# A hybrid decoder layer on eight cores: states requested sooner, output weights later, the output projection behind the first of two evictions, gate projections exchanged, the last output in halves

## The chip, the cores and the metric

The program runs on all 8 cores of one Trainium2 chip, the same code on each, with a data-parallel split: each core takes one prompt of 2048 tokens and 16 of the 128 sample sequences. The cores do not exchange data. The metric is the device time of the slowest core in microseconds (us).

## The reference

One inference step of a 1-layer decoder with two parallel groups of heads, then a feed-forward part with a short convolution. Cut to what matters:

```python
h = _rmsnorm(x, w_norm1)
proj = h @ w_in                                   # 1024 -> 4096
qa, fa, ia, ga, qb, kb, vb, gb = split(proj)      # 8 x 512
f = lb + (1.0 - lb) * sigmoid(fa)                 # 4 heads of 128
oa, s_a_new = _hgrn2_chunked(qa, 1.0 - f, log(f), ia, s_a)
oa = _rmsnorm(oa, norm_a) * silu(ga)              # per head
qr, kr = _rope(qb, pos), _rope(kb, pos) * 128 ** -0.5
ob, s_b_new = _retention_chunked(qr, kr, vb, s_b, log_gamma)
ob = _groupnorm(ob, norm_b) * silu(gb)            # per head
x = x + concat(oa, ob) @ w_out
h = _rmsnorm(x, w_norm2)
up = h @ w_up                                     # 1024 -> 2 x 2816
c = conv_b + sum(ext[:, j:j + nt] * conv_w[j] for j in range(3))   # causal, over positions
u, g = split(c)
x = x + (silu(g) * u) @ w_down
y = _rmsnorm(x, w_norm_f)
```

Both recurrences carry a 128 x 128 state per head. It starts at zero for a prompt and is read from memory (state_hgrn, state_ret) for each of the sample sequences of 8 tokens; new states and the last two rows of `up` are outputs too.

## The kernel before

A core has 17 tiles of 128 tokens: 16 of its prompt and one, tile 16, with its 16 sample sequences. Each engine runs a program written out by hand (`sync`, `pool`, `tensor`, `scalar`, `vector`); the order on each engine is the order of the calls, and semaphores tie them. A name such as `a_ogT` is a semaphore that ScalarE raises; `d_` is VectorE's, `t_` TensorE's (PE), `p_` GpSimd's, `l_` that of a load.

**Loads.** GpSimd's queue brings the weights and casts them from float32 to bf16 on the way: first w_in in eight blocks of 512 columns, in the order FA, QA, RQ, RK, VA, VB, GA, GB (`load_win`), then the two halves of w_out (line 595). Sync's queue brings x tiles (`load_x`, line 398), rope tables and the sample states (`load_sin`, line 409): sixteen half-megabyte pieces, one per half head, in three buffers `Sin`; it stores the updated states again (`store_sin`).

**Mixer.** The first three tiles (the samples, then prompt tiles 0 and 1) are taken together, each projection for all three behind the other, in the order of the weight blocks. Then follow 14 steps i = 3 to 16. In PE's order a step is: `Pf` (forget gate, line 839), `Psc` (scores, 973), `so` (read-out of one sample state, 1049 and 1051), `Prq`, `Pog` (transposes of the gated output `og`, 1020), `Prk`, `Py` for two column halves (output projection, 1032), `Pu` (state increment, 1001), `Pq` (850), `su` (increment of one sample state, 1065), `Po` (outputs, 986 and 988), `Pva`, `Pvb`, two groups of transposes `T1` and `T2`, `Pga`, `Pgb` (the gates), `PkT`, `Pqk`. Line 858 is the product of all row projections. The tile of `Pog` and `Py` is three behind the one that is projected.

ScalarE evicts: `thx` and `ffx` (f, lines 1272 and 1278), `sox`, `ogTx` (the transposed `og` in two halves, lines 1358 and 1359, one signal `a_ogT` behind the second), the square of the next x tile (1260), `cast` of the next sample state to bf16 (`Sinb`, 1382), the values, the gates `gax` and `gbx` (1303, 1307), `ktx`, `qkx` and `onx` (the normalised outputs, 1346 and 1348). VectorE has the scan over f (1597, 1607), rope (1656), `x1x` (the residual, 1715), `Sadd` (state plus increment, 1689, which frees the PSUM banks into which `su` writes), `uadd` (the sample state plus its increment), the statistics of the outputs and others. GpSimd has small normalisation chains, of which `mvp` (ending with line 646) gives `onx` its factors, the rope sums `rp` (618, 619) and the scaling of states.

**Feed-forward.** Four super-tiles s = 0 to 3 of 512 tokens; in each, 22 pairs of feature tiles c (line 1199) go through PE, ScalarE (1523), VectorE (1866, 1869) and GpSimd (804), then the down-projection (1174) for each 128-token tile in two column halves. The up weights `Wfi` take the place of w_in as it falls free; the last four pairs (c = 18 to 21) lie where w_out lay, and can be requested only behind the last `Py`. In the first super-tile a function `tail(c)` on each engine puts what is left of the mixer between the pairs. The output is square and sum (1557), a root on GpSimd (732, 737), scaling on VectorE (`yx`, 1851) and a store (535).

## Time and profile before

| | |
|---|---|
| time, median of 2 runs | 957.83 us (957.74 to 957.92) |
| the profiled execution | 958.05 us |
| its span, slowest core (core 1) | 956.5 us |
| spans of cores 0 to 7 | 948.6, 956.5, 949.9, 955.2, 954.1, 955.0, 945.4, 953.6 us |
| PE busy on core 1 | 894.8 us, 94% of the span |
| VectorE, ScalarE, GpSimd busy | 65%, 53%, 39% |

The span is from the first to the last instruction of a core; the time has a little more around it. Where no core is named, rows are of core 1. A row of a timeline gives start and length in us, the engine, the line, the operation with the tile that it writes and those that it reads, how many instructions are merged, and in brackets how long the engine stood idle ahead of it and for whom.

### The profile page before, as it was taken

What the parts mean: (1) busy time and instruction counts of PE and PEld (TensorE: products, weight loads), DVE (VectorE), ACT (ScalarE), POOL (GpSimd) and SP (SyncE); (2) the same over time, 40 slices, a digit from 0 to 9 for tenths busy, and PEclk for the clock granted to TensorE, in tenths of its full rate; (3) what the DMA queues carried; (4) which work ended last, traced back from release to release, by engine and by line L of the source; (5) the groups of instructions that cost most, each with busy time, mean ns of one, the idle gap of its engine ahead of it and who ended that gap; (6) DMA issues with size and microseconds to landing.
All of it is one profiled execution on the core that took longest, in us unless ns stands there. A gap on an engine that the chain in (4) does not pass through costs nothing.

```text
span 956.5 us, 20202 instructions; the slowest of 8 cores (945.4 to 956.5 us)
## 1 busy us (share of the span) xinstructions
PE 894.8 (94%) x5992; PEld 478.3 (50%) x5992; DVE 624.5 (65%) x1088; ACT 505.7 (53%) x1137; POOL 375.3 (39%) x726
## 2 busy tenths in 40 slices
PE   3987999999999999999897999999999999999996
PEld 3544565656565656544343444444444444444442
DVE  1945676767676767648776338886288872788822
ACT  3237666666667777565664125663166641566510
POOL 5005555555444444464342114443044430344400
PEclk9998999999999999998898999999999999999999
DMA  9996252233333333499969331001220012300012
GB/s 179 170 195 152 94 137 93 94 105 105 104 105 105 105 105 104 123 170 190 176 126 198 105 120 64 7 7 45 88 95 7 7 51 70 113 8 3 6 45 110
DMA packets 33048, 92.83 MB, mean 97 GB/s; under 512 B 3504, under 2 KB 9904, under 8 KB 32944
## 3 DMA queue, kind: packets, MB, share of 16 engines
q1 hardware_dynamic: 25632, 63.77, 20.3%
q0 software_dynamic: 7312, 27.79, 18.3%
q8 instruction: 52, 0.85, 0.4%
q14 instruction: 52, 0.43, 0.2%
HBM read 88.68 MB, written 30.65 MB: 125 GB/s over the span
## 4 chain that ended last, share of the span: by engine, by line
PE 50%; ACT 16%; issue 10%; DVE 9%; DMA 9%; POOL 4%; ACTq 1%; DVEq 0%; POOLq 0%; SPq 0%
PE ps L1174 17%; PE ps L1199 10%; PE ps L858 10%; PE ps L1032 6%; DMA RA_win<-w_in 5%; DVE cc L1866 5%; DVE cc L1869 4%; ACT cc L1523 3%; ACT og L1348 2%; PE ps L850 2%; DMA RA_wfi<-w_fi 2%; ACT og L1346 1%; ACT ccS L1542 1%; DMA Sin<-ss 1%; ACT ff L1278 1%
## 5 line engine op out<-in xcount | busy, mean ns | idle before, releaser
L1199 PE MATMUL ps<-h2T,RA_wfi 128*128 128x512 bf16 x1280 | 297.0, 388 | 13.0 <-DVE cc L1869 8.0
L1199 PEld LDWEIGHTS ps<-h2T,RA_wfi 128*128 128x128 bf16 x1280 | 123.8, 99 | 165.4 <-issue 44.3
L858 PE MATMUL ps<-RA_win,hT 128*128 128x512 bf16 x816 | 188.5, 382 | 1.6 <-DMA RA_win<-w_in 1.5
L1866 DVE SCALAR_TENSOR_TENSOR cc<-ps,convw,cc 128x511 f32<-128x511 f32 x176 | 131.1, 745 | 36.4 <-ACT carry L1528 34.9
L1174 PE MATMUL ps<-Wfo,actT 128*128 128x512 bf16 x704 | 153.4, 380 | 0.0
L1523 ACT ACTIVATE cc<-ps,convw 128x512 f32<-128x512 f32 x176 | 133.2, 780 | 23.1 <-PE ps L1199 22.8
L1869 DVE SCALAR_TENSOR_TENSOR cc<-ps,convw,cc 128x510 f32<-128x510 f32 x176 | 131.7, 748 | 18.7 <-DVE cc L1866 0.5
L804 POOL TENSOR_TENSOR actT<-cc,sgl 128x512 bf16<-128x512 f32 x88 | 103.3, 1174 | 75.1 <-DVE cc L1869 64.8
L858 PEld LDWEIGHTS ps<-RA_win,hT 128*128 128x128 bf16 x816 | 77.5, 98 | 85.6 <-issue 7.8
L1493 ACT ACTIVATE sgl<-cc 128x512 bf16<-128x512 f32 x88 | 55.4, 630 | 118.5 <-POOL cc L785 102.1
L1174 PEld LDWEIGHTS ps<-Wfo,actT 128*128 128x128 bf16 x704 | 68.9, 98 | 83.2 <-issue 2.3
L1897 DVE TENSOR_TENSOR X<-ps,X 128x512 f32<-128x512 f32 x34 | 23.2, 690 | 110.2 <-PE ps L1174 110.2
L1557 ACT ACTIVATE xj<-X 128x1024 bf16<-128x1024 f32 x17 | 18.0, 1057 | 133.1 <-DVE X L1897 133.1
L785 POOL TENSOR_TENSOR cc<-cc,hl 128x2 f32<-128x2 f32 x132 | 25.7, 195 | 131.2 <-DVE cc L1869 130.2
L1032 PE MATMUL ps<-RA_wout,ogT 128*128 128x512 bf16 x272 | 61.4, 379 | 5.2 <-ACT ogT L1359 5.2
L1682 DVE TENSOR_TENSOR scm<-ps,cbf 128x1024 bf16<-128x1024 f32 x16 | 19.6, 1223 | 60.3 <-PE ps L973 60.3
L732 POOL TENSOR_SCALAR st<-st 128x1 f32<-128x1 f32 x17 | 3.2, 190 | 133.3 <-ACT xj L1557 133.3
L1032 PEld LDWEIGHTS ps<-RA_wout,ogT 128*128 128x128 bf16 x272 | 25.7, 97 | 40.3 <-issue 11.4
L600 POOL TENSOR_SCALAR st<-st 128x1 f32<-128x1 f32 x14 | 2.7, 189 | 95.4 <-ACT xn L1260 95.4
L839 PE MATMUL ps<-hT,RA_win 128*128 128x128 bf16 x544 | 34.2, 223 | 4.4 <-ACT sg L1307 2.2
L839 PEld LDWEIGHTS ps<-hT,RA_win 128*128 128x128 bf16 x544 | 32.0, 100 | 6.6 <-issue 6.6
L618 POOL TENSOR_TENSOR qtok<-rt,rt 128x512 bf16<-128x512 bf16 x16 | 18.5, 1155 | 37.7 <-DVE rt L1659 21.9
(179 smaller groups left out, 1347.1 us busy)
## 6 DMA issues: line engine op xcount, KB each, us to landing
X<-x SPq DMA_DIRECT2D x18, 512.0 KB, 4.7
x1s<-X SPq DMA_DIRECT2D x17, 512.0 KB, 3.2
X<-x1s SPq DMA_DIRECT2D x17, 512.0 KB, 3.4
y<-X SPq DMA_DIRECT2D x17, 512.0 KB, 2.6
RA_win<-w_in POOLq DMA_DIRECT2D x8, 1024.0 KB, 26.4
Sin<-ss SPq DMA_DIRECT2D x16, 512.0 KB, 5.4
nss<-Sin SPq DMA_DIRECT2D x16, 512.0 KB, 4.2
RA_wfi<-w_fi POOLq DMA_DIRECT2D x8, 1024.0 KB, 21.8
```

Source lines behind the costliest of these rows:

```text
L785: e.tensor_tensor(out=cv[:, 0:2], in0=cv[:, 0:2], in1=hl[:, gft, :], op=ALU.add).then_inc(p_cv, 1)
L804: e.tensor_tensor(out=actT[:, c, :], in0=cc[f % 4][:], in1=sgl[j % 2][:], op=ALU.mult).then_inc(p_act, 1)
L839: ins = e.matmul(quarter(fbank(i), h), lhsT=Win[:, FA, k, h * 128:(h + 1) * 128], rhs=hT[i % 3][:, k, :], start=k == 0, stop=k == 7)
L858: ins = e.matmul(bank(bk), lhsT=hT[i % 3][:, k, :], rhs=Win[:, m, k, :], start=k == 0, stop=k == 7)
L1032: ins = e.matmul(bank(O0 + hf), lhsT=ogT[:, j, :], rhs=Wout[:, hf, j, :], start=j == 0, stop=j == 7)
L1174: return e.matmul(bank(dbank(nd)), lhsT=lhs, rhs=Wfo[:, c, hf * 512:(hf + 1) * 512], start=c == 0, stop=c == 21)
L1199: ins = e.matmul(bank(f % 4), lhsT=w, rhs=h2T[:, :, k, :], start=k == 0, stop=k == 7)
L1493: e.activation(out=sgl[j % 2][:], in_=cc[f % 4][:], func=AF.Silu).then_inc(a_sgl, 1)
L1523: e.activation(out=cv[:], in_=up, func=AF.Identity, scale=convw[:, 88 + gft:89 + gft], bias=convw[:, 132 + gft:133 + gft]).then_inc(a_cv, 1)
L1866: k = own.mark(e.scalar_tensor_tensor(out=cv[:, 1:512], in0=up[:, 0:511], scalar=w1, in1=cv[:, 1:512], op0=ALU.mult, op1=ALU.add))
L1869: e.scalar_tensor_tensor(out=cv[:, 2:512], in0=up[:, 0:510], scalar=w0, in1=cv[:, 2:512], op0=ALU.mult, op1=ALU.add).then_inc(d_cv, 1)
L1897: e.tensor_tensor(out=Xh, in0=bank(dbank(nd)), in1=Xh, op=ALU.add).then_inc(d_dn, 1)
```

## The change

The change has five parts.

1. Sync asks for x tile 3 and state 0 when block VB of w_in has landed (before: GA), for state 1 behind GA (before: GB), for state 2 behind GB as before.
2. GpSimd asks for w_out behind `rp(0)` and behind the landing of GB (before: right behind the eight blocks of w_in).
3. `ogTx` signals each half, and `Py`'s first column half waits for the first signal at its first product and for the second at its fifth.
4. In the 14 steps `Pgb` stands ahead of `Pga` and `gbx` ahead of `gax`; the wait for `d_og`, which keeps the gates' buffer, is now on both.
5. The last up weights come in two transfers of two pairs each (`load_wfi(8)`, `load_wfi(9)`) with a semaphore for each, instead of one of four pairs. The last output tile is squared in halves, its two sums are added on GpSimd, and it is scaled and stored in halves.

```diff
@@ sync
-            e.wait_ge(l_win[GA], 16)
+            e.wait_ge(l_win[VB], 16)
             load_x(3)
             load_sin(0)
+            e.wait_ge(l_win[GA], 16)
+            load_sin(1)
             e.wait_ge(l_win[GB], 16)
-            load_sin(1)
             load_sin(2)
...
+                    if r < NT - 1:
+                        e.dma_start(out=y_d[n * 128:(n + 1) * 128, :], in_=X[XS2[r % 3]][:]).then_inc(o_y[r % 3], 16)
+                    else:
+                        e.dma_start(out=y_d[n * 128:(n + 1) * 128, 0:512], in_=X[XS2[r % 3]][:, 0:512]).then_inc(o_y[r % 3], 16)
+                        e.wait_ge(d_y, r + 2)
+                        e.dma_start(out=y_d[n * 128:(n + 1) * 128, 512:1024], in_=X[XS2[r % 3]][:, 512:1024]
+                                    ).then_inc(o_y[r % 3], 16)
@@ pool
-            for hf in range(2):
-                e.dma_start(out=Wout[:, hf].rearrange("p k n -> p (k n)"), in_=w_out_d[:, hf * 4096:(hf + 1) * 4096],
-                            max_dma_last_dim=8192).then_inc(l_wout[hf], 16)
...
             rp(0)
+            e.wait_ge(l_win[GB], 16)
+            for hf in range(2):
+                e.dma_start(out=Wout[:, hf].rearrange("p k n -> p (k n)"), in_=w_out_d[:, hf * 4096:(hf + 1) * 4096],
+                            max_dma_last_dim=8192).then_inc(l_wout[hf], 16)
             rp(2)
...
                     e.wait_ge(t_y, 34)
-                    e.dma_start(out=Wfi[:, 16:20].rearrange("p c k a f -> p c (k a f)"), in_=w_fi_d[:, 18:22],
-                                max_dma_last_dim=8192).then_inc(l_wfi[9], 16)
+                    load_wfi(8)
+                    load_wfi(9)
                     load_wfo(3, 13, 19)
...
+                        e.wait_ge(a_ysq, r + 1)
+                        k = own.mark(e.tensor_scalar(out=st[:, 13:14], in0=st[:, 8:9], scalar1=1.0 / 1024, scalar2=EPS,
+                                                     op0=ALU.mult, op1=ALU.add))
+                        e.wait_ge(own_p, k)
+                        e.wait_ge(a_ysq, r + 2)
+                        k = own.mark(e.tensor_scalar(out=st[:, 14:15], in0=st[:, 12:13], scalar1=1.0 / 1024,
+                                                     scalar2=st[:, 13:14], op0=ALU.mult, op1=ALU.add))
+                        e.wait_ge(own_p, k)
+                        e.tensor_tensor(out=st[:, 15:16], in0=st[:, 14:15], in1=mhalf, op=ALU.pow).then_inc(p_yrs, 1)
@@ tensor
-                    e.wait_ge(a_ogT, k + 1)
+                    e.wait_ge(a_ogT, 2 * k + 1)
...
                 for j in range(8):
+                    if hf == 0 and j == 4:
+                        e.wait_ge(a_ogT, 2 * k + 2)
...
                 T2(k1)
+                Pgb(i)
                 Pga(i)
-                Pgb(i)
...
-                            e.wait_ge(l_wfi[min(c // 2, 9)], 16)
+                            e.wait_ge(l_wfi[c // 2], 16)
@@ scalar
             def gbx(i):
                 e.wait_ge(t_gb, i + 1)
+                if i >= 3:
+                    e.wait_ge(d_og, i - 2)
...
-                e.activation(out=ogT[:, 0:4, :], in_=src[:, 0:4], func=AF.Identity, scale=nwa)
+                e.activation(out=ogT[:, 0:4, :], in_=src[:, 0:4], func=AF.Identity, scale=nwa).then_inc(a_ogT, 1)
...
+                gbx(i)
                 gax(i)
-                gbx(i)
...
+                    if r == NT - 1:
+                        e.wait_ge(d_dn, 2 * r + 1)
+                        e.activation(out=xj[:, 0:512], in_=X[XS2[r % 3]][:, 0:512], func=AF.Square, accum_out=st[:, 8:9]
+                                     ).then_inc(a_ysq, 1)
@@ vector
-            yx(r)
+            xs = X[XS2[r % 3]]
+            e.wait_ge(p_yrs, r + 1)
+            for hf in range(2):
+                xh = xs[:, hf * 512:(hf + 1) * 512]
+                e.scalar_tensor_tensor(out=xh, in0=xh, scalar=st[:, 15:16], in1=wnf[:, hf * 512:(hf + 1) * 512], op0=ALU.mult,
+                                       op1=ALU.mult).then_inc(d_y, 1)
```

How the instructions stand. On GpSimd's queue, around the start of the mixer (`qz` is cleared at the end of the set-up, `qtok` and `ktok` are the sums of `rp`; `l_win7` is GB), before:

```order
L593 MEMSET qz_87 128x1088
L595 DMA RA_wout<-w_out 128x2x2048 x2
L618 TENSOR_TENSOR qtok_79<-rt_77,rt_78 128x512 [waits d_rope]
L619 TENSOR_TENSOR ktok_101<-rt_77,rt_78 128x512
L618 TENSOR_TENSOR qtok_79<-rt_77,rt_78 128x512 [waits d_rope,t_qk,t_u]
L619 TENSOR_TENSOR ktok_100<-rt_77,rt_78 128x512
```

and after the change, in the same place of GpSimd's queue:

```order
L600 MEMSET qz_87 128x1088
L622 TENSOR_TENSOR qtok_79<-rt_77,rt_78 128x512 [waits d_rope]
L623 TENSOR_TENSOR ktok_101<-rt_77,rt_78 128x512
L671 DMA RA_wout<-w_out 128x2x2048 [waits l_win7]
L671 DMA RA_wout<-w_out 128x2x2048
L622 TENSOR_TENSOR qtok_79<-rt_77,rt_78 128x512 [waits d_rope,t_qk,t_u]
L623 TENSOR_TENSOR ktok_100<-rt_77,rt_78 128x512
```

The two requests for w_out have moved behind the first `rp`, with a wait for GB, and the second `rp` now stands behind that wait.

On PE, in the middle of step 3, from `Prk` over `Py` to `Pu`, before:

```order
L858 MATMUL ps<-RA_win,hT_71 128x512 [waits a_ga,l_win3]
L858 MATMUL ps<-RA_win,hT_71 128x512 x7
L1032 MATMUL ps<-RA_wout,ogT_113 128x512 [waits l_wout0,a_on,d_mv,a_ogT]
L1032 MATMUL ps<-RA_wout,ogT_113 128x512 x7
L1032 MATMUL ps<-RA_wout,ogT_113 128x512 [waits l_wout1]
```

and after the change, in the same place on PE:

```order
L877 MATMUL ps<-RA_win,hT_71 128x512 [waits a_ga,l_win3]
L877 MATMUL ps<-RA_win,hT_71 128x512 x7
L1053 MATMUL ps<-RA_wout,ogT_113 128x512 [waits l_wout0,a_on,d_mv,a_ogT]
L1053 MATMUL ps<-RA_wout,ogT_113 128x512 x3
L1053 MATMUL ps<-RA_wout,ogT_113 128x512 [waits a_ogT]
L1053 MATMUL ps<-RA_wout,ogT_113 128x512 x3
L1053 MATMUL ps<-RA_wout,ogT_113 128x512 [waits l_wout1]
```

The first column half of `Py` is cut in two, with a second wait for `a_ogT` between its fourth and fifth product.

On PE, at the end of a step, from `T2` over the gates to `PkT`, before (`l_win6` is GA):

```order
L1012 MATMUL ps<-cbf_50,xn_68_117 128x128 [waits a_xn2,d_S,d_us]
L1012 MATMUL ps<-cbf_50,xn_68_117 128x128 x7
L858 MATMUL ps<-RA_win,hT_71 128x512 [waits d_rope,l_win6]
L858 MATMUL ps<-RA_win,hT_71 128x512 x7
L858 MATMUL ps<-RA_win,hT_71 128x512 [waits a_va,l_win7]
L927 MATMUL ps<-cbf_50,qkT_99 128x128 [waits d_kT,d_qT,a_ktok,a_so]
```

and after the change, in the same place on PE:

```order
L1031 MATMUL ps<-cbf_50,xn_68_117 128x128 [waits a_xn2,d_S,d_us]
L1031 MATMUL ps<-cbf_50,xn_68_117 128x128 x7
L877 MATMUL ps<-RA_win,hT_71 128x512 [waits a_va,l_win7]
L877 MATMUL ps<-RA_win,hT_71 128x512 x7
L877 MATMUL ps<-RA_win,hT_71 128x512 [waits d_rope,l_win6]
L946 MATMUL ps<-cbf_50,qkT_99 128x128 [waits d_kT,d_qT,a_ktok,a_so]
```

The product with block GB and its wait for `a_va` now stand first, the one with GA and its wait for `d_rope` second.

## Rows read from the trace of the kernel before

**Rows 1.** PE's waits on core 1: total us, times, longest us

```profile
PE ps L1049 <- ACT Sinb L1382: 7.3, 3, 4.3
PE ps L1032 <- ACT ogT L1359: 5.2, 13, 0.5
PE ps L1199 <- DMA RA_wfi<-w_fi: 4.9, 1, 4.9
```

**Rows 2.** PE's waits on core 4

```profile
PE ps L1199 <- DMA RA_wfi<-w_fi: 1.7, 1, 1.7
```

**Rows 3.** Timeline of PE, start of the mixer

```profile
65.47 3.61 PE L858 MATMUL ps<-RA_win,hT 128*128 128x512 bf16 x16 [0.44 <-DMA RA_win<-w_in]
73.39 0.27 PE L1049 MATMUL ps<-vv,scmS 128*128 128x128 bf16 x1 [4.30 <-ACT Sinb L1382]
...
88.10 0.22 PE L1049 MATMUL ps<-vv,scmS 128*128 128x128 bf16 x1 [0.74 <-ACT Sinb L1382]
```

**Rows 4.** Timeline of Sync's DMA queue

```profile
57.00 0.33 SPq L398 DMA_DIRECT2D X<-x  x1
```

**Rows 5.** Line 552, its four last issues: duration ns, first and last start us

```profile
L552 POOL DMA_DIRECT2D RA_win<-w_in x4: 716/727/781, 15.7 to 17.9; - x4
...
DMA to landing us min/median/max: 29.0/36.7/47.5
```

**Rows 6.** Line 595, both issues

```profile
L595 POOL DMA_DIRECT2D RA_wout<-w_out x2: 741/744/746, 21.6 to 22.3; - x2
...
DMA to landing us min/median/max: 52.2/57.3/62.4
```

**Rows 7.** Timeline of ScalarE, same stretch

```profile
74.11 1.06 ACT L1260 ACTIVATE xn<-X 128x1024 bf16<-128x1024 f32 x1
...
84.26 1.14 ACT L1346 ACTIVATE og<-ps,mv 128x128 bf16<-128x128 f32 x4
```

**Rows 8.** Timeline of GpSimd, same stretch

```profile
80.74 0.20 POOL L646 TENSOR_TENSOR mv<-pw,mv 128x4 f32<-128x4 f32 x1
```

**Rows 9.** Timeline of PE on core 4

```profile
86.39 0.22 PE L1049 MATMUL ps<-vv,scmS 128*128 128x128 bf16 x1 [0.85 <-ACT Sinb L1382]
```

**Rows 10.** Timeline of PE, one step and the next one's start

```profile
227.28 1.95 PE L839 MATMUL ps<-hT,RA_win 128*128 128x128 bf16 x32 [0.17 <-ACT sg L1307]
...
240.87 0.39 PE L1065 MATMUL ps<-vblk,ktok 32*128 32x512 bf16 x2 [0.18 <-DVE S L1689]
...
251.11 1.11 PE L839 MATMUL ps<-hT,RA_win 128*128 128x128 bf16 x17 [0.17 <-ACT sg L1307]
```

**Rows 11.** Timeline of VectorE, same step

```profile
232.34 1.58 DVE L1597 TENSOR_TENSOR_SCAN G<-ff,zeros 128x128 f32<-128x128 f32 x4 [0.32 <-ACT ff L1278]
...
239.40 1.22 DVE L1689 TENSOR_TENSOR S<-ps,S 128x1024 f32<-128x1024 f32 x1
```

**Rows 12.** Line 719, the last up-projection weights

```profile
L719 POOL DMA_DIRECT2D RA_wfi<-w_fi x1: 806/806/806, 490.8 to 490.8; - x1
...
DMA to landing us min/median/max: 20.1/20.1/20.1
```

**Rows 13.** Engines by stretch; the last three are granted clock, DMA share, GB/s

```profile
510.00:515.00 5.00, 3.88 (x10) 1.40 (x11) 0.00 (x0) 0.16 (x1) 0.95 (x1) 0.50 1.02 203
```

**Rows 14.** Timeline of PE, start of the first down-projection

```profile
528.46 17.82 PE L1174 MATMUL ps<-Wfo,actT 128*128 128x512 bf16 x79
```

**Rows 15.** Line 561, its last issue

```profile
L561 POOL DMA_DIRECT2D Wfo<-w_fo x1: 803/803/803, 506.7 to 506.7; - x1
...
DMA to landing us min/median/max: 23.5/23.5/23.5
```

**Rows 16.** Timeline of ScalarE, the end

```profile
949.76 1.06 ACT L1557 ACTIVATE xj<-X 128x1024 bf16<-128x1024 f32 x1 [8.35 <-DVE X L1897]
```

**Rows 17.** Timeline of VectorE, the end

```profile
952.11 1.28 DVE L1851 SCALAR_TENSOR_TENSOR X<-X,st,wnf 128x1024 f32<-128x1024 f32 x1 [1.31 <-POOL st L737]
```

**Rows 18.** DMA issues of the page: engine, times, KB each, us to landing

```profile
y<-X SPq DMA_DIRECT2D x17, 512.0 KB, 2.6
```

More of the change, by code:

```diff
@@ L355, in build_program @@
         l_wout, l_wnf = [sem("l_wout%d" % i) for i in range(2)], sem("l_wnf")
-        l_wfi = [sem("l_wfi%d" % i) for i in range(10)]
+        l_wfi = [sem("l_wfi%d" % i) for i in range(11)]
         l_wfo = [sem("l_wfo%d" % i) for i in range(5)]
@@ L534, in sync @@
                     e.wait_ge(d_y, r + 1)
-                    e.dma_start(out=y_d[n * 128:(n + 1) * 128, :], in_=X[XS2[r % 3]][:]).then_inc(o_y[r % 3], 16)
+                    if r < NT - 1:
[5 more added lines that the diff above has]
+                                    ).then_inc(o_y[r % 3], 16)
                     if r + 3 < NT:
@@ L543, in sync @@
             for i in range(3):
-                e.wait_ge(o_y[i], 16 * ((NT - i + 2) // 3))
+                e.wait_ge(o_y[i], 16 * ((NT - i + 2) // 3 + (1 if i == (NT - 1) % 3 else 0)))
             e.wait_ge(o_nc, 16)
@@ L813, in pool @@
                 for n in DOWN[s]:
-                    yrs(r)
+                    if r < NT - 1:
+                        yrs(r)
+                    else:
+                        e.wait_ge(a_ysq, r + 1)
[7 more added lines that the diff above has]
+                        e.tensor_tensor(out=st[:, 15:16], in0=st[:, 14:15], in1=mhalf, op=ALU.pow).then_inc(p_yrs, 1)
                     r += 1
@@ L1551, in scalar @@
                 for n in DOWN[s]:
-                    e.wait_ge(d_dn, 2 * r + 2)
                     if r == 0:
@@ L1556, in scalar @@
                         e.wait_ge(p_yrs, r)
-                    e.activation(out=xj[:], in_=X[XS2[r % 3]][:], func=AF.Square, accum_out=st[:, 8:9]).then_inc(a_ysq, 1)
+                    if r == NT - 1:
+                        e.wait_ge(d_dn, 2 * r + 1)
+                        e.activation(out=xj[:, 0:512], in_=X[XS2[r % 3]][:, 0:512], func=AF.Square, accum_out=st[:, 8:9]
+                                     ).then_inc(a_ysq, 1)
+                    e.wait_ge(d_dn, 2 * r + 2)
+                    if r < NT - 1:
+                        e.activation(out=xj[:], in_=X[XS2[r % 3]][:], func=AF.Square, accum_out=st[:, 8:9]).then_inc(a_ysq, 1)
+                    else:
+                        e.activation(out=xj[:, 512:1024], in_=X[XS2[r % 3]][:, 512:1024], func=AF.Square, accum_out=st[:, 12:13]
+                                     ).then_inc(a_ysq, 1)
                     r += 1
```

## The prediction

> **What bounds the kernel now.** I read the views in this order: spans of the cores, TensorE's waits, the start in order of time, one step of the mixer with the three engines beside it, the first up-projection, and the end. The time is that of the slowest of eight cores, so a saving counts only as far as every core has it. TensorE (PE) is busy 94% of the slowest span, so what can go is its idle time. [rows 1] lists it on core 1: 7.3 us before the sample states' read-outs (three waits, the longest 4.3), 5.2 us in 13 waits for the eviction of ogT, 4.9 us once for the last up-projection weights. Core 4, which ends at 954.1 us, waits only 1.7 us for those weights [rows 2]. This difference decides the sum.
>
> **The start.** In [rows 3] PE stands 4.30 us before so(0) at 73.39 and 0.74 before so(2) at 88.10; each time ScalarE's cast of the states is late. Sync asked for x tile 3 at 57.00, when GA had landed, and for state 0 right behind it [rows 4]. Of the four weight loads asked for at 15.7 to 17.9 the first landed 29.0 us later (44.7), the last 47.5 us later (65.4); the median 36.7 is the mean of the middle two, so VB landed at about 50.2 [rows 5].
>
> So x tile 3 and state 0 are asked for some 6.8 us sooner and state 1 some 8.4 us sooner (57.0 instead of 65.4), while state 2 stays behind GB. They now share the DMA engines with GA and GB. GA landed 6.8 us behind VB with nothing beside it, GB 8.4 us behind GA with state 0 beside it; the output weights, asked for at 21.6 and 22.3, landed 52.2 and 62.4 us later, at 73.8 and 84.7, so 8.4 and then 10.9 us apart in company [rows 6]. I take 8.4 to 10.9 us for a megabyte in company. GA then lands at 57 to 58 (PE needs it at 58.8, so nothing is lost) and GB at 66 to 69; I take 67.4, two microseconds late. PE waits those 2 us; the two products of gb that follow take 3.6 us [rows 3], and so(0) starts at about 71, because state 0 has been cast by 67. State 1 lands at about 70, and its cast stands on ScalarE behind gb's evictions, the square of x tile 3 and the copy of so(0): so(1) starts near 74.6.
>
> so(2) has another limit. Its cast stands on ScalarE behind onx(0), which needs GpSimd's normalisation factors. That chain waits for the square of x tile 3, which ends at 75.2 [rows 7], and its last link ends at 80.9 [rows 8], 5.7 us later. From the start of onx(0) at 84.26 to so(2) at 88.10 it is 3.8 us [rows 3, 7]. After the change the square ends at 72.7, since it stands right behind gb's evictions; the factors are there at 78.4, and onx(0) and the cast put **so(2) at 82.3**. On core 1 this is 5.8 us sooner than 88.10; on core 4, which started so(2) at 86.39 [rows 9], 4.1 us.
>
> The output weights leave the queue in front of rp(0) and are asked for behind GB, at 67.4 to 69. What stands behind the wait for GB and the two issues (0.74 us each [rows 6]) on GpSimd is rp(2), two short additions; its reader Pqk(2) stands behind so(1), and GpSimd's next job, rsx(3), waits for the square at 72.7 anyway: no cost. Both loads together took 19.3 us in company (65.4 to 84.7), so the second lands at 87 to 88.5. Its reader, the second half of Py(0), comes 6.1 us behind so(2), at 88.4. The cover is down to a microsecond. The same step has a second late piece: state 3 may be asked for only after GpSimd has scaled and Sync has stored state 0, and that chain moves 2 us only. I take 0.8 us for the two (bounds 0 and 3). Net: **5.0 us on core 1, 3.3 on core 4**.
>
> **The 14 mixer steps.** A step takes 23.8 us (227.28 to 251.11) and PE shows 0.17 us before Pf for the gate eviction [rows 10], and 5.2 / 13 = 0.4 us before Py for ogT [rows 1]. The split of ogT's signal and the exchange of the gates remove both: 13 x 0.57 = 7.4 us by PE's waits. I do not count it. Behind Py comes su, which needs Sadd on VectorE: Sadd starts at 239.40, takes 1.22 and ends at 240.62 [rows 11]; su starts 0.25 us later, at 240.87 [rows 10]. VectorE runs from the scan at 232.34 to the end of Sadd without waiting for PE, and the scan waits for ff, the last link of a row of ScalarE work (k, qk, onx, tanh, ff) that begins behind the *second* gate eviction, whichever gate that is. From su on PE works without a pause to that eviction again. The loop is closed, and none of its links is shortened. What PE saves before Py it then waits before su: the 0.18 us there becomes 0.6 to 0.7. I leave **0.3 us** in all, for steps in which VectorE's x1x is released by Py (bounds 0 and 7.4). Pgb goes in front of Pga and needs va's eviction; between va's product and Pgb stand vb's product and two transposes, more than that eviction takes.
>
> **The last up-projection weights.** One transfer of 2 MB brings the weights of feature pairs 18 to 21; it was asked for at 490.8 and landed 20.1 us later, at 510.9 [rows 12]. PE stood from 506.2 [rows 1]. Now pairs 18, 19 and 20, 21 come in two, asked for one behind the other; the first half lands near 501 to 502, so the wait for it goes. The second half lands near 511.7, and PE, not having stood, reaches pair 20 at 506.2 + 6.9 = 513.1: covered. On core 1 more goes with the wait. The granted clock was 0.50 from 510 to 515 [rows 13], behind the pause, so that the 64 products from 511.1 to 528.46 took 17.3 us; at the 0.22 us of the ones behind them [rows 14] they take 14.0. This gives 3.3 us more if the clock holds. What is late next is the last load of down weights: asked for at 506.7, landed at 530.2 [rows 15]. The down-projection started at 528.46, needs it 9.7 us later (45 products at 0.22), that is at 538; moved 8.2 us ahead, it needs it at 529.9. That costs 0.4 us. So core 1 gains 4.9 + 3.3 - 0.4 = **7.8 us**. Core 4 gains its wait alone, **1.7 us**.
>
> **The end.** The last tile's square (1.06 us, from 949.76) becomes a half of 0.6, since its first half runs while PE is still busy; VectorE's scaling (1.28 us from 952.11) is cut in two and the first half is sent while the second is scaled [rows 16, 17]. The square gives 0.45 us. The second half of y is sent no sooner than before, but is 256 KB instead of 512, and y's transfers land 2.6 us after issue [rows 18]. I give it 0.3 us (bounds -0.3, if two transfers cost more than one, and 0.9). In all **0.8 us**. The Trainium skill, "DMA: Bandwidth & Descriptors", section "Anatomy of one DMA", gives a transfer 2.0 us plus its bytes over 436 GB/s, an estimate of 3.2 us for the whole and 2.6 for the half; by it this end would be 0.6 instead of 0.3 us, and the sum 0.3 lower.
>
> **Sum.** Core 1: 956.5 - 5.0 - 0.3 - 7.8 - 0.8 = 942.6. Core 4: 954.1 - 3.3 - 0.3 - 1.7 - 0.8 = 948.0. Core 4 becomes the slowest. The profiled execution took 958.05 us for a span of 956.5, 1.55 more, so 949.5. That execution is 0.2 above the median of the runs, 957.83; against the median I say **949.3 us**, 0.9% less. The gain is about 8.5 us though core 1 alone loses 14.
>
> **Rivals.**
> *(a) The step waits go in full.* If su's wait for Sadd were only the last of several that PE's own pace sets, 7 us more would go: 942. For it: the profile books only 0.18 us to that wait in the step of [rows 10]. Against: VectorE shows no wait for PE between the scan and Sadd. 10%.
> *(b) The transfers eat the start.* If GB lands at 70 and the second output weights at 91, core 4 keeps nothing of its 3.3 us: 952.6. For it: 10.9 us for the last megabyte. Against: every byte moved ahead is gone later. 14%.
> *(c) A wait takes the place of the one for the weights.* If the two halves land together, or the down weights come 2 us later, core 4 keeps none of its 1.7: 951. For it: the cover of pair 20 is 1.4 us and that of the down weights is none. 10%.
> *(d) Slower than before.* The output weights, asked for 46 us later, become the bound of the first step: PE stands in Py(0) with everything of the step behind it. This decides from a landing of about 97 us, 9 us after it is needed, since it must use up all the other gains; if the pair took twice its 19.3 us it would land at 106 and the time would be 958 + 9 = 967. Against: nothing else is queued in front of it then. 2%.
> *(e) The change does nothing to the slowest core*, because another slice of lowered clock falls on it: 955 to 958. 4%.
>
> **How the numbers follow.** My forecast, 946.5 to 951.5, has 60%. With (a) left out at the low end and (b), (c) taken in, the range is 943.5 to 953.5: below it lies (a), above it (d) and (e). A measurement of this kernel can tell about 2% from no change, which is 938.7 and 977.0; only (a) with a better start would reach the one (2%), only (d) at its worst the other (1%).
>
> **What the profile after would show.** Start: so(0) near 71, so(1) near 74.6, so(2) near 82.3; GB's products begin near 67.4; the wait for the casts shrinks from 7.3 to about 2 us, nearly all before so(2). Steps: still 23.7 to 23.8 us; no wait for ogT, none for sg before Pf, and 7 to 8 us of waits of su for Sadd. First up-projection: no wait for its weights, no half clock at 510. End: from the last square's start to the end of the span 5.9 instead of 6.7 us. The prediction is wrong if a step is 0.5 us shorter (then I mis-read the loop), if so(2) stays behind 85, or if die 1's cores lose more clock than before.

## The result, and the profile after

The changed kernel takes **954.76 us** in the median, against 957.74 for the kernel before on the same chip: ratio 0.9964, 95% interval 0.9952 to 0.9975 (formed over all counted executions; the two medians alone give 0.9969). That is 3.0 us where I had forecast 8.5; 954.76 lies above my range (943.5 to 953.5). Some executions of every kernel are 2% or more longer as a whole, with a lower granted clock on the cores of a die; times and ratios here are of the others. The profiled execution took 956.01 us. As predicted, core 4 is now the slowest, here and in 7 of the 12 executions counted; but it has not gained anything. The view of the cores:

```profile
core 1: 948.6 us, clock 0.989
...
core 4: 954.5 us, clock 0.978
core 5: 954.1 us, clock 0.976
```

Core 1 went from 956.5 to 948.6, core 4 from 954.1 to 954.5. To see where, I laid the starts of single operations of both kernels side by side (mean over the eight cores of the profiled executions, us):

| | so(0) | so(1) | so(2) | Pf of step 7 | first up-projection | first down-projection | last product | end |
|---|---|---|---|---|---|---|---|---|
| before | 73.4 | 79.5 | 87.1 | 179.3 | 416.6 | 523.8 | 944.6 | 952.3 |
| after | 71.5 | 74.8 | 83.1 | 179.5 | 417.1 | 521.4 | 942.6 | 949.5 |
| difference | -1.9 | -4.7 | **-4.0** | +0.2 | **+0.5** | -2.4 | -2.0 | -2.8 |

The four microseconds that the start gains are there at so(2) and gone by step 7, four steps later. On core 4 it is 3.9 us gained at so(2) (86.39 to 82.46) and 2.0 lost at the first up-projection (416.5 to 418.5): 5.9 us given back. On core 1, 5.8 gained and 0.2 left. The waits for ogT and for the last up weights are gone, as forecast. PE's waits on core 4, which answer to [rows 1, 2]:

```profile
PE ps L1086 <- DVE S L1720: 7.4, 13, 0.7
PE ps L992 <- issue: 4.9, 13, 0.4
...
PE ps L1053 <- DMA RA_wout<-w_out: 3.5, 1, 3.5
PE ps L1070 <- ACT Sinb L1405: 2.6, 2, 2.1
```

No row for ogT, for the gates' eviction or for the last up weights is left. In their place su waits 7.4 us in 13 steps for Sadd (0.9 before), and w_out, which nobody waited for before, costs 3.5. One row is not in the forecast: PE stands 4.9 us in 13 steps before `Psc` (line 992), where the kernel before shows no wait on any core and the changed one 4.9 to 5.1 on all eight; experiment 4 comes back to it. The timeline of PE on core 4 at the start, which answers to [rows 3, 9]:

```profile
67.42 3.61 PE L877 MATMUL ps<-RA_win,hT 128*128 128x512 bf16 x16 [1.95 <-DMA RA_win<-w_in]
70.87 0.22 PE L1070 MATMUL ps<-vv,scmS 128*128 128x128 bf16 x1
...
74.23 0.22 PE L1070 MATMUL ps<-vv,scmS 128*128 128x128 bf16 x1 [0.53 <-ACT Sinb L1405]
...
82.46 0.22 PE L1070 MATMUL ps<-vv,scmS 128*128 128x128 bf16 x1 [2.08 <-ACT Sinb L1405]
...
86.86 1.89 PE L1053 MATMUL ps<-RA_wout,ogT 128*128 128x512 bf16 x8
92.25 3.57 PE L1053 MATMUL ps<-RA_wout,ogT 128*128 128x512 bf16 x8 [3.50 <-DMA RA_wout<-w_out]
```

GB at 67.4, so(0) at 70.9, so(1) at 74.2, so(2) at 82.5: the forecast said 67.4, 71, 74.6, 82.3. The gain at so(2) is uneven: on core 0 and on core 2 it is 2.2 us, and core 6 starts it 0.8 later than before. Then the second half of w_out, which was asked for behind GB,

```profile
67.82 1.45 POOL L671 DMA_DIRECT2D RA_wout<-w_out  x2 [19.81 <-DMA RA_win<-w_in]
```

lands at 92.1, 23.6 us behind its own issue, instead of at the 87 to 88.5 of the forecast (86.1 to 91.6 on the other cores). And the other late piece, state 3, is later too. Sync's queue on core 4, before and then after:

```profile
86.41 0.34 SPq L418 DMA_DIRECT2D nss<-Sin  x1
89.86 0.33 SPq L409 DMA_DIRECT2D Sin<-ss  x1
```

```profile
83.50 0.34 SPq L418 DMA_DIRECT2D nss<-Sin  x1
92.50 0.33 SPq L409 DMA_DIRECT2D Sin<-ss  x1
```

The store of state 0 is issued 2.9 us sooner, and state 3 is asked for 2.6 us later, since its buffer is free only when the store has landed: 3.4 us after issue before, 8.9 us now, with w_out still coming in. (In the mean of the cores 3.1 us before and 6.3 now; core 4 is the worst.) ScalarE on core 4, before and then after:

```profile
94.87 1.06 ACT L1382 ACTIVATE Sinb<-Sin 128x1024 bf16<-128x1024 f32 x1 [2.98 <-DMA Sin<-ss]
```

```profile
97.07 1.06 ACT L1405 ACTIVATE Sinb<-Sin 128x1024 bf16<-128x1024 f32 x1 [9.38 <-DMA Sin<-ss]
98.03 1.13 ACT L1286 ACTIVATE xn<-X,st 128x1024 bf16<-128x1024 f32 x1
99.07 1.04 ACT L1388 ACTIVATE xn<-X 128x1024 bf16<-128x1024 f32 x1
```

ScalarE's queue is in order. Its cast of state 3 is read only in the next step, but it stands 9.4 us (3.0 before; in the mean of the cores 6.2 against 1.8), with `xnx` of the next tile and the square of the residual tile behind it, and GpSimd's chain behind those. The cast starts 2.2 us later than before where so(2) had started 3.9 sooner, 6.1 us in all, about what core 4 gives back. GpSimd:

```profile
100.36 0.19 POOL L611 TENSOR_SCALAR st<-st 128x1 f32<-128x1 f32 x1 [11.45 <-ACT xn L1388]
```

How it reaches PE shows best on core 1, which hardly waited for w_out. PE's waits there from 84 to 180 us, after the change:

```profile
PE ps L1039 <- DVE og L1738: 2.0, 1, 2.0
...
PE ps L1031 <- ACT xn L1392: 1.7, 1, 1.7
...
PE ps L1053 <- DMA RA_wout<-w_out: 0.7, 1, 0.7
```

None of these three waits is there in the kernel before. `T2` stands 1.7 us for ScalarE's `xn2x`, and in the next step `Pog` stands 2.0 us for `og`, since `onx` had waited for GpSimd's factors:

```profile
109.38 1.14 ACT L1369 ACTIVATE og<-ps,mv 128x128 bf16<-128x128 f32 x4 [2.25 <-POOL mv L650]
```

Together with w_out's 0.7 this is 4.4 of the 5.6 us that core 1 gives back. The six cores that never waited for w_out gave back 2.5 to 6.2 us.

The clock has a part too. Behind the 3.5 us pause of core 4 the granted clock is at its lower level (1.2 GHz) for most of this window, where before it was full. On core 1 it is 0.96 where it was half before [rows 13], though 0.81 in the five microseconds behind that. Windows of core 4 and then of core 1, columns as in [rows 13]:

```profile
91.00:98.00 7.00, 5.75 (x31) 3.55 (x32) 2.71 (x5) 0.93 (x1) 0.00 (x0) 0.53 0.39 115
```

```profile
510.00:515.00 5.00, 5.00 (x24) 2.20 (x22) 4.58 (x7) 2.86 (x8) 2.15 (x2) 0.96 1.04 205
```

Between so(2) and the first up-projection no core shows the lower level before; after the change cores 0, 2, 3 and 7 show 3.4 us of it and cores 4 and 5 show 6.8.

### The profile page after: what moved, and what is told of

Its sections match the earlier page's. It is cut to its first block, busy times and chain, and to the rows that moved or that the text cites. A ratio compares the mean times of both kernels' runs of the same rounds, so it can differ in the third digit from the quotient of the medians.

```text
span 954.5 us, 20244 instructions; the slowest of 8 cores (945.8 to 954.5 us)
## 1 busy us (share of the span) xinstructions
PE 893.3 (94%) x5992; PEld 479.0 (50%) x5992; DVE 626.7 (66%) x1089; ACT 505.8 (53%) x1139; POOL 376.1 (39%) x728
## 4 chain that ended last, share of the span: by engine, by line
PE 42%; DVE 17%; ACT 13%; issue 12%; DMA 7%; POOL 6%; ACTq 1%; DVEq 1%; POOLq 0%; SPq 0%
PE ps L1195 17%; PE ps L877 10%; PE ps L1220 9%; DMA RA_win<-w_in 5%; DVE cc L1897 5%; DVE cc L1900 4%; ACT cc L1546 4%; ACT og L1371 2%; DVE G L1628 2%; DVE Pc L1638 2%; PE ps L1053 2%; DVE S L1720 1%; ACT ccS L1565 1%; ACT og L1369 1%; POOL cc L793 1%
## 5 line engine op out<-in xcount | busy, mean ns | idle before, releaser
L1195 PE MATMUL ps<-Wfo,actT 128*128 128x512 bf16 x704 | 155.4, 384 | 0.0
L1053 PE MATMUL ps<-RA_wout,ogT 128*128 128x512 bf16 x272 | 64.1, 390 | 3.5 <-DMA RA_wout<-w_out 3.5
L858 PE MATMUL ps<-hT,RA_win 128*128 128x128 bf16 x544 | 34.6, 225 | 2.6 <-DVE hT L1599 1.5
L869 PE MATMUL ps<-hT,RA_win 128*128 128x128 bf16 x544 | 33.9, 223 | 0.0
```

Source lines behind the costliest of these rows:

```text
L858: ins = e.matmul(quarter(fbank(i), h), lhsT=Win[:, FA, k, h * 128:(h + 1) * 128], rhs=hT[i % 3][:, k, :], start=k == 0, stop=k == 7)
L869: ins = e.matmul(quarter(qbank(i), h), lhsT=Win[:, QA, k, h * 128:(h + 1) * 128], rhs=hT[i % 3][:, k, :], start=k == 0, stop=k == 7)
L1053: ins = e.matmul(bank(O0 + hf), lhsT=ogT[:, j, :], rhs=Wout[:, hf, j, :], start=j == 0, stop=j == 7)
L1195: return e.matmul(bank(dbank(nd)), lhsT=lhs, rhs=Wfo[:, c, hf * 512:(hf + 1) * 512], start=c == 0, stop=c == 21)
```

## The experiments

My theory after this: **the store of state 0 beside w_out delays state 3, and ScalarE's queue and the closed loop of the steps turn that into lost start**. The rivals: the exchange of the gates and the split signal cost something in the steps; or the earlier start is worth nothing in any case.

Each ratio is against the kernel before on the same chip as the experiment: chip 2 for 1, 2, 4 and 5 (956.6 us), chip 10 for 3, 6, 7 and 8 (955.8), chip 1 for 9 to 11 (956.3). The changed kernel itself was run only with the result. Starts of the first up-projection can be set against its 417.1 us all the same: kernels that share the start of the kernel before reach it at 416.6 (result), 416.8 (experiment 4) and 416.0 (5). Behind it the granted clock differs: 0.93 in the up-projection of the changed kernel and 0.91 before, 0.96 to 0.99 in all the experiments, so times from there on are compared by ratios alone. Whether chip or kernel makes that difference is not shown.

**1. w_out asked for as before.** The rest of the change stays.

```diff
+            for hf in range(2):
+                e.dma_start(out=Wout[:, hf].rearrange("p k n -> p (k n)"), in_=w_out_d[:, hf * 4096:(hf + 1) * 4096],
+                            max_dma_last_dim=8192).then_inc(l_wout[hf], 16)
...
             rp(0)
-            e.wait_ge(l_win[GB], 16)
-            for hf in range(2):
...
             rp(2)
```

> The changed kernel with one part undone: the output weights are asked for right behind the eight blocks of w_in again, the states still sooner. My theory (the start's gain goes because the output weights, asked for at 68 us, are still on the DMA engines when state 0 is stored and state 3 is asked for, so that ScalarE stands 9.4 us in front of the cast of state 3 with the squares and casts of the next tiles behind it): the wait in front of that cast falls to 4 or 5 us, PE never waits for the output weights, the first up-projection starts near 413 to 414 us (417.1 in the mean over the cores in the changed kernel) and the time is 950 to 952 us. Rival 1 (asking for the states sooner is itself what costs, through GA and GB): start of the up-projection near 417 and 954.5 to 956 us. Rival 2 (only PE's wait for the output weights counts): core 4 gains 3.5 us and cores without that wait, such as 3 and 7, gain nothing.

Measured: 950.63 us, 0.9944 [0.9932, 0.9956]. On core 4, Sync's queue and ScalarE:

```profile
85.14 0.34 SPq L418 DMA_DIRECT2D nss<-Sin  x1
88.01 0.33 SPq L409 DMA_DIRECT2D Sin<-ss  x1
```

```profile
91.92 1.06 ACT L1404 ACTIVATE Sinb<-Sin 128x1024 bf16<-128x1024 f32 x1 [0.89 <-DMA Sin<-ss]
```

The store takes 2.8 us and the cast waits 0.89; in the mean of the cores it is 3.4 us and 2.5 (6.3 and 6.2 after the change). so(2) is as early as after the change (83.3 against 83.1 in the mean) and the first up-projection is at 414.2 instead of 417.1. Putting w_out last bought nothing at so(2) and cost 2.9 us behind it. The second rival, PE's wait for w_out alone, falls with it: from so(2) on, every core is faster than in the changed kernel, those without that wait by 2.2 to 3.5 us.

**2. w_out late as in the change, but the cast of state 3 behind the tile's other work.**

```diff
-                for u in units(i + 1):
-                    cast(u)
+                if i > 3:
+                    for u in units(i + 1):
+                        cast(u)
...
                 xn2x(k1)
+                if i == 3:
+                    cast(3)
```

> The changed kernel with one piece of ScalarE's order moved: in step 3 the cast of state 3 stands behind the normalisation of the finished tile instead of ahead of the next x tile's. The transfers are as in the changed kernel. My theory (what is lost is ScalarE's queue behind the cast): state 3 lands as late as before (93 to 97 us), but the first up-projection starts near 413 to 415 us on the cores that do not wait for the output weights; PE's wait for those weights stays (3.5 us on core 4); time 950.5 to 952.5 us. If the late transfers cost in another way than through this cast, the up-projection still starts near 417 and the time is 954 to 956 us.

Measured: 950.36 us, 0.9941 [0.9928, 0.9955]; the first up-projection at 414.6. State 3 is as late as in the changed kernel (it lands at 95.3 against 95.1 in the mean), and PE still waits for w_out, 1.2 to 2.3 us on three cores. From so(2) to the first up-projection it is 331.0 us instead of 334.1, so 3.1 of the 4.6 us lost are back. So most of the loss was neither the late state in itself nor PE's wait for w_out, but the cast's place in ScalarE's queue.

**3. Both repairs.**

> The changed kernel with both repairs of the start: output weights asked for as before the change, and the cast of state 3 in step 3 behind the normalisation of the finished tile. Theory: each alone gave 2.5 to 3 us back at the start of the first up-projection (414.2 and 414.6 us instead of 417.1). If they cure the same wait, the two together give 3.5 to 4.5 us, 412.6 to 413.6 us, and a time of 949 to 950.5 us; if they cured different ones, 411.5 us and 948 us.

Measured: 948.89 us, 0.9934 [0.9922, 0.9946], the first up-projection at 414.3. **A miss**: the two do not add, they cure the same wait. From so(2) to the first up-projection it is still 330.5 us, against 329.5 before and 334.1 after the change. What takes this last microsecond is not shown. A part may be the clock: six cores show 3.4 us at the lower level in this stretch and take 330.5 to 330.8 us, the two without it 330.1, and the kernel before shows none.

**4. The mixer steps alone**: the kernel before with the change's parts 3 and 4.

```diff
-                    e.wait_ge(a_ogT, k + 1)
+                    e.wait_ge(a_ogT, 2 * k + 1)
...
+                Pgb(i)
                 Pga(i)
-                Pgb(i)
```

> The kernel before with two parts of the change alone: ogT's signal split and the gates exchanged. My theory (a step is a closed loop through ScalarE, VectorE and su, and PE's wait only moves from Py to su): the step stays at 23.7 to 23.8 us, su waits 7 to 8 us in all for Sadd, and the time is 957.2 to 958.2 us. Rival (the waits of 5.2 and 2.2 us go in full): 950.5 us, a step of 23.2 us.

Measured: 956.94 us, 1.0007 [0.9996, 1.0017]. PE's waits:

```profile
PE ps L1067 <- DVE S L1693: 7.4, 13, 0.7
...
PE ps L973 <- issue: 5.0, 13, 0.5
```

7.4 us of waits went, and they came back in two places. PE is 0.6 us further ahead at `Py`, and nothing is left of it at su. It is 0.3 us ahead at `Pf`, and nothing is left of that at `Psc`, the next products, which read qkT. In both kernels `Psc` starts 0.67 us behind the end of ScalarE's eviction of qkT, which stands behind the second gate eviction. PE before, then PE and ScalarE in this run, all on core 1:

```profile
227.28 1.95 PE L839 MATMUL ps<-hT,RA_win 128*128 128x128 bf16 x32 [0.17 <-ACT sg L1307]
229.21 0.61 PE L973 MATMUL ps<-qkT 128*128 128x128 bf16 x8
```

```profile
227.20 1.95 PE L839 MATMUL ps<-hT,RA_win 128*128 128x128 bf16 x32
229.52 0.61 PE L973 MATMUL ps<-qkT 128*128 128x128 bf16 x8 [0.37 <-issue]
```

```profile
227.82 1.03 ACT L1337 ACTIVATE qkT<-ps 128x1024 bf16<-128x1024 bf16 x1
```

So the exchange of the gates moved its wait from `Pf` to `Psc`, by these rows; it was not tried by itself. Rival (a) of the prediction is dead, and so is the idea that the steps lost something.

**5. The two halves of the last up weights alone**, on the kernel before.

```diff
-                    e.dma_start(out=Wfi[:, 16:20].rearrange("p c k a f -> p c (k a f)"), in_=w_fi_d[:, 18:22],
-                                max_dma_last_dim=8192).then_inc(l_wfi[9], 16)
+                    load_wfi(8)
+                    load_wfi(9)
```

> The kernel before with one part of the change alone: the last up-projection weights in two transfers. My theory: the wait of 4.9 us and the half clock behind it go on core 1 (7 to 8 us from its span), core 4 gains 1.7 us, so the slowest core gains less than core 1: 953.5 to 955.5 us. Rival (the second half or the down weights take the place of the wait): 956.5 to 958 us.

Measured: 953.52 us, 0.9968 [0.9956, 0.9981], the first down-projection at 517.0 in the mean instead of 524.6 in experiment 4 on the same chip. By the ratios, this small part alone gives as much as the whole change. On its slowest core a new wait stands in the place of the old:

```profile
PE ps L1174 <- DMA Wfo<-w_fo: 3.0, 1, 3.0
```

That is rival (c), and it came on five of the eight cores, with 1.6 to 3.0 us.

**6. The start alone**: the kernel before with parts 1 and 2.

> The kernel before with the first two parts of the change alone: states asked for sooner, output weights behind the landing of the last block of the input weights. Theory (what the states win is given back in steps 3 to 5): so(2) starts near 83 us, 4 us sooner, and the first up-projection at 416.5 to 417.5 us, no sooner than in the kernel before; time 956 to 958 us where the kernel before takes 956.8 to 957.7. Rival (the start does give its gain, and another part of the change takes it away): first up-projection at 413.5 us or less and 953 to 954 us.

Measured: 958.21 us, 1.0027 [1.0017, 1.0037]; so(2) at 82.8, 4.3 us sooner than before, and the first up-projection at 416.8, no sooner than 416.6. A start that is 4 us ahead was worth nothing. **A miss** in the time, which I had expected unchanged: it is 2.6 us worse. The mean of the cores' spans is not (951.1 against 950.7); the slowest core is. Core 5, the slowest in the profile:

```profile
PE ps L1201 <- DMA RA_wfi<-w_fi: 5.8, 1, 5.8
```

Four cores wait 5.8 to 5.9 us for the last up weights here, which part 5 of the change takes away. That this is the cause is argued, not shown. It bears on the sum of the parts: +0.27% (1 and 2), +0.07% (3 and 4) and -0.32% (the weights) make about nothing, the whole change gives -0.36%, and the end, not run by itself, is worth 0.7 to 0.8 us, under 0.1%. The parts do not add; the start costs more alone than in company.

**7. The loop of the steps opened.** If VectorE's path to Sadd is what closes the loop, then shorten it: `Pu` ahead of `Py` on PE, Sadd ahead of `x1x` on VectorE, and the rope sums and the scaling of S ahead of `rs2` on GpSimd.

```diff
+                Pu(k)
                 Py(k1, 0)
                 Py(k1, 1)
-                Pu(k)
...
                 ropex(i)
+                Sadd(k)
                 x1x(k1)
-                Sadd(k)
```

> The changed kernel with the loop of a step opened at the link that I name as its bound. PE makes the state increment (Pu) ahead of the output projection (Py); VectorE adds it to the state (Sadd) ahead of the residual (x1x), so that Sadd ends about 1.2 us sooner in a step; on GpSimd the rope sums and the first half of the state's scaling go ahead of the root of the finished tile, whose input now comes 1.2 us later. Theory (su waits for Sadd, and this alone keeps the step at 23.8 us): su's wait of 7.5 us goes, a step takes 23.2 to 23.3 us, the first up-projection starts 6 to 7 us sooner than in the changed kernel, near 410 to 411 us, and the time is 947 to 949 us. Rival (another link, GpSimd's factors for onx or the scan, is as late and takes over at once): the step stays at 23.6 us or more, the time within 2 us of the changed kernel.

Measured: 946.76 us, 0.9907 [0.9894, 0.992]. No wait of su for Sadd is left. The first up-projection is at 407.8, 9.3 us sooner than in the changed kernel where I had expected 6 to 7: 13 steps give 6.5, and the rest is the start's loss, which is now made up (experiment 8). Two rows of PE and two of VectorE, one step apart:

```profile
236.55 0.39 PE L1090 MATMUL ps<-vblk,ktok 32*128 32x512 bf16 x2
...
259.83 0.39 PE L1090 MATMUL ps<-vblk,ktok 32*128 32x512 bf16 x2
```

```profile
234.53 1.21 DVE L1724 TENSOR_TENSOR S<-ps,S 128x1024 f32<-128x1024 f32 x1
...
257.82 1.21 DVE L1724 TENSOR_TENSOR S<-ps,S 128x1024 f32<-128x1024 f32 x1
```

Sadd now ends 0.8 us before su, and a step is 23.28 us. The 0.5 us of a step that the change only moved is there once these orders are changed. The three exchanges were made together, so which of them are needed is not shown; PE's wait before `Psc` is still there (5.1 us).

**8. The opened loop with both repairs of the start.**

> The changed kernel with both repairs of the start and with the loop of a step opened (state increment ahead of the output projection, Sadd ahead of the residual). By the theory the gains add: first up-projection near 406 to 407 us, time 943 to 945.5 us. If the loop is closed by another link at once: 949 to 950.5 us, as with the repairs alone.

Measured: 946.29 us, 0.9903 [0.989, 0.9916]; the first up-projection at 407.4 against 407.8 in 7. **A miss**: in an open loop, the late start is caught up by itself, and its repair is worth nothing more.

**9. GpSimd out of VectorE's way.** In step 3, VectorE's `og` and its scan are long beside GpSimd's scaling of two states. VectorE after the change on core 4:

```profile
81.70 2.27 DVE L1738 TENSOR_TENSOR og<-og,sg 128x1024 bf16<-128x1024 bf16 x1
83.90 3.06 DVE L1628 TENSOR_TENSOR_SCAN G<-ff,zeros 128x128 f32<-128x128 f32 x4
```

and GpSimd:

```profile
81.53 4.20 POOL L665 TENSOR_TENSOR Sin<-Sin,ES 128x1024 f32<-128x1024 f32 x2
```

Was this the remaining microsecond? Experiment 1 with the second scaling moved into step 4:

```diff
-                for u in units(i - 1):
-                    esc(u)
+                if i > 3:
+                    for u in units(i - 1) if i > 4 else (1, 2):
+                        esc(u)
```

> The changed kernel with w_out asked for as before, and GpSimd's scaling of state 1 moved from right behind that of state 0 to the head of step 4, so that in step 3 VectorE's scan over f (3.06 us beside GpSimd, 1.4 to 1.6 without) has GpSimd idle beside it. Theory (VectorE is slowed by GpSimd's scaling, and the closed loop keeps what is lost): that scan takes 1.4 to 1.6 us, the next links of step 3 come 1.5 us sooner, and the first up-projection, at 414.2 us in the mean of the cores with w_out early alone, comes 1.0 to 1.5 sooner, at 412.7 to 413.2; time 0.993 of before. Rival (the long scan is a matter of this tile or of its data, or step 3 waits for ScalarE anyway): the scan stays at 3 us, or is shorter and the first up-projection stays at 414.2; time 0.9944.

Measured: 951.84 us, 0.9962 [0.9947, 0.9977], the first up-projection at 416.1. **A miss.** The scan is short now, but VectorE then waits for PE, so its length was not on the path. VectorE on core 6:

```profile
84.47 1.36 DVE L1628 TENSOR_TENSOR_SCAN G<-ff,zeros 128x128 f32<-128x128 f32 x4
...
89.50 1.23 DVE L1687 TENSOR_TENSOR rt<-ps,rope 128x1024 bf16<-128x1024 f32 x1 [1.68 <-PE ps L877]
```

And 1.9 us were lost instead. State 1 is now stored 13.9 us later than in experiment 1 (means of the cores), and so state 4 is asked for 13.5 us later; the cast of state 4, for which ScalarE did not stand on any core in experiment 1, stands 0.9 to 3.5 us on all eight. Sync and ScalarE of the same core:

```profile
107.85 0.34 SPq L418 DMA_DIRECT2D nss<-Sin  x1
...
114.09 0.33 SPq L409 DMA_DIRECT2D Sin<-ss  x1
```

```profile
119.49 1.06 ACT L1405 ACTIVATE Sinb<-Sin 128x1024 bf16<-128x1024 f32 x1 [3.49 <-DMA Sin<-ss]
```

**Neither theory named this.** By the rows it is the mechanism of the changed kernel once more, made by other means: a state that comes late, a cast that stands in front of ScalarE's queue, and a first up-projection that is late by about as much.

**10. The down weights.** The loop of 7, and the first down-projection takes its pairs in three passes.

```diff
-                    for c0_, c1_ in ((0, 13), (13, 22)):
+                    for c0_, c1_ in ((0, 13), (13, 19), (19, 22)):
```

> The changed kernel with the shortened mixer loop (Pu ahead of Py, Sadd ahead of x1x, GpSimd's rope sums ahead of rs2; 0.9907 of before), and the first down-projection taking its pairs in three passes (0 to 12, 13 to 18, 19 to 21) over its three half tiles instead of two (0 to 12, 13 to 21). The last three pairs' weights are then needed 12 products, 2.6 us, later. Theory (a wait for the last down weights has taken the place of the one for the up weights as soon as PE is earlier): the waits for Wfo, 1.5 to 4 us on the slowest cores, fall to 0 to 1.4, and the time to 0.988 to 0.9895. Rival (the load follows the same issue and other cores set the end): the waits shrink and the time stays at 0.9907.

Measured: **943.6 us, 0.9867 [0.9852, 0.9882]**, a little better than I expected; a wait for `Wfo` is left on one core alone, 1.1 us.

**11. All of it**: 10, with w_out asked for as before and the scaling of state 1 in step 4.

> Everything at once: the changed kernel, w_out asked for as before, the shortened loop, the scaling of state 1 in step 4, the down-projection's first half tiles in three passes. With the loop open the repairs of the start were worth nothing (0.9903 against 0.9907), so I expect no more than the passes give: the first up-projection at 407 us in the mean, time 0.988 to 0.9895 of before. If the scan's 1.5 us add to it, 0.987.

Measured: 943.33 us, 0.9862 [0.9847, 0.9878]; the first up-projection at 407.1. Not to be told from 10. Both beat the kernel before by 1.3% and the changed kernel by 1%.

## Why the prediction was wrong

**The step that failed** is the term for what comes behind so(2): "I take 0.8 us for the two (bounds 0 and 3)", the two being the second half of w_out and the late state 3. It measured 5.6 us on core 1, 5.9 on core 4 and 4.6 in the mean, outside even its own bound of 3. I had named both pieces and mis-sized them. For w_out I worked out a landing at 87 to 88.5, from 19.3 us in company; on core 4 it took 24.7 from GB's landing (67.4 to 92.1). For state 3 I wrote that its chain "moves 2 us only", which leaves the store as quick as in the kernel before: 2.7 us on core 1 and 3.4 on core 4, when nothing else was being moved. But the change itself puts w_out beside that store, and it took 6.7 and 8.9 us. And I gave the late state no reader but PE, when the price is what ScalarE has standing behind the cast (experiments 1 and 2). The loop that swallowed the gain in the steps, which I had just argued, also keeps every delay that enters it: I used this in one direction only.

Point by point:
- *Start up to so(2)*: right for the two cores it was worked out for. GB, so(0), so(1), so(2) within 0.4 us on core 4, GB's 1.95 us wait too. In the mean so(2) gained 4.0 us, on core 6 nothing.
- *Steps, 0.3 us*: right in the size and in the link through Sadd, incomplete in the path. A step on PE is 23.8 us still, su waits 7.4 us (forecast 7 to 8) behind Sadd. But I let everything that PE saves arrive at su, and the gates' part came back before `Psc`, a wait of 4.9 us in 13 steps that the forecast does not have (experiment 4). PE and VectorE in one step, to be set against [rows 10, 11]:

```profile
242.45 0.39 PE L1086 MATMUL ps<-vblk,ktok 32*128 32x512 bf16 x2 [0.66 <-DVE S L1720]
```

```profile
240.99 1.21 DVE L1720 TENSOR_TENSOR S<-ps,S 128x1024 f32<-128x1024 f32 x1
```

Sadd ends at 242.20 and su starts 0.25 us later, as before.

- *Last up weights*: 7.4 us on core 1 from the first up-projection to the first down-projection (111.4 to 104.0; forecast 8.2 before the down weights), and 1.0 on core 4 (107.4 to 106.5; forecast 1.7). The wait for the down weights is 0.6 us on core 1 (forecast 0.4).
- *End*: right. From the last square's start to the end 6.0 us (forecast 5.9, [rows 16, 17] had 6.7):

```profile
948.51 0.63 ACT L1587 ACTIVATE xj<-X 128x512 bf16<-128x512 f32 x1 [4.03 <-DVE X L1928]
```

The last half of y landed 2.1 us after its issue instead of the whole tile's 2.6 [rows 18]. The prediction's estimates of 2.6 and 3.2 us are 0.5 and 0.6 us too long here: the fit in the Trainium skill, "DMA: Bandwidth & Descriptors", section "Anatomy of one DMA", is for transfers issued by GpSimd, and y's are issued by Sync.
- *Core 4 the slowest*: right, and by my sum it should have ended at 948.0. The 6.5 us between are 5.1 of the term above (5.9 for 0.8), 0.2 of so(2), 0.3 that the steps were to give, 0.7 of the weights, and 0.2 from the first down-projection to the last product. One of the signs of being wrong that I had named came in part: the granted clock of core 4 fell from 0.983 to 0.978, though the median of its die rose from 0.982 to 0.984.
- *The rivals*: (b), "the transfers eat the start", named the place and gave 952.6, still 2 us too low, since it took the start's gain as the most that could be lost. (c) did not happen in the changed kernel but does in each version that is earlier. (a) and (d) fell.

Shown by experiment: that w_out beside the store and the cast's place in ScalarE's queue lose most of the start's gain (1, 2; the rows of 9 fit), that parts 3 and 4 alone give nothing and that the step is shorter once the way through Sadd is (4, 7), that the halves of the last up weights alone give about what the whole change gives (5). Open: about 1 us between so(2) and the first up-projection that neither repair brings back, why the start alone makes the slowest core 2.6 us slower, and how much of the up-projection's lower clock in the changed kernel is the chip's.

## What to carry to other kernels

When a change moves a large load, ask what small transfers it will now run beside, and what in-order queue stands behind the one who waits for them: what the small store's delay costs is set by the work that stands behind the wait, not by its bytes. In a loop that closes over another engine, a wait taken from one engine reappears in front of the next and a delay put in stays in while the loop is closed; find the link that closes it and shorten that first, here by an exchange on each of PE, VectorE and GpSimd (0.5 us in each step). And after each gain look which load is now the last: it was the up weights, then the down weights, and the cheapest line of all (three passes instead of two) gave 0.4%.

## What the hardware showed that I had not expected

- The store of state 0, half a megabyte, took 2.6 to 4.2 us over the eight cores of the kernel before, with w_out landed, and 4.7 to 8.9 us after the change, with the second half of w_out, a casting load of a megabyte, under way (on core 4, the 8.9, the end of the first half too). The Trainium skill, "DMA: Bandwidth & Descriptors", section "Queues, rings and completion order", says that each DMA engine goes round between the queues that have work, a packet at a time; the rows agree in that the small store is stretched by what else is queued, though it is issued from another queue.
- VectorE's product `og` took 2.27 us beside GpSimd's scaling and takes 0.69 in later steps, its four scans took 3.06 us beside it and 1.36 without (experiment 9). The Trainium skill, "SBUF — State Buffer", section "SBUF: two separate sides", has VectorE and GpSimd share one pair of ports under a lock that is held for a whole instruction, also for a VectorE operation with two operands in SBUF; the rows agree with a wait for the running instruction: `og` starts 0.17 us behind the first scaling and ends 0.3 us behind that one's end (half of 4.20 us from 81.53), and the scans end 1.2 us behind the end of the second.
